# Hybrid encoder trunk on one core: the gate of the last conv block made among the third block's taps, rotations and row evictions dealt between the last block's taps

### What does this kernel compute?

```python
h = x * (1.0 + sc_a) + sh_a                    # scale and shift from c
proj = h @ w_in                                # (T, 1024) @ (1024, 2560)
q, k, v, u = jnp.split(proj, [512, 1024, 1536], axis=-1)
q = _partial_rope(q, pos)                      # 16 of each 64 columns are rotated
k = _partial_rope(k, pos)
o = attention(q, k, v)                         # two softmax maps a head, RMS norm a head
u_a, u_g = jnp.split(u, 2, axis=-1)
glu = u_a * jax.nn.sigmoid(u_g)                # the gate, 512 channels
cv = causal_depthwise_conv(pad(glu), conv_w) + conv_b     # 31 taps a channel
cv = jax.nn.silu(_layer_norm(cv, conv_ln_g, conv_ln_b))   # statistics over the 512 channels
mix = jnp.concatenate([o, cv], axis=-1) @ w_out
x = _layer_norm(ALPHA * x + g_a * mix, ln1_g, ln1_b)
x = _layer_norm(ALPHA * x + g_f * moe(x * (1.0 + sc_f) + sh_f), ln2_g, ln2_b)
```

### What does the change do?

VectorE: block 3's gate stands inside block 2's taps, behind tap 16. Four of the ten rotations stand inside block 3's taps, behind taps 3, 8, 13 and 18. ScalarE: the wait for `conv_done` ahead of the row evictions is gone, and block 3's nine scalings come three at a time behind the first three row evictions, where they used to come ahead of all. The steps of the conv statistics stand one or two iterations later in the projection loop. `scaled`, `pool_sum` and `odd_sum` lie in a stretch of `ring` of their own, and `new_conv` lies where `sig` was. GpSimd's load of the cached keys no longer waits for `conv_done`. No instruction is added or taken out.

```diff
-        new_conv = ring[:, o + 1024 + 2 * NTOK:o + 1024 + 2 * NTOK + 1024].rearrange("p (b c) -> p b c", b=2)
+        new_conv = ring[:, o + 1024:o + 2048].rearrange("p (b c) -> p b c", b=2)
+        conv_at = o + 1024 + 2 * NTOK
...
-        scaled = [ring[:, at:at + CW] for at in (o - 4096 - 1024 + n * CW for n in range(3))]
-        pool_sum = scaled[2]
-        odd_sum = ring[:, o - 600:o - 600 + CW]
+        scaled = [ring[:, conv_at + n * CW:conv_at + (n + 1) * CW] for n in range(2)]
+        pool_sum, odd_sum = (ring[:, conv_at + n * CW:conv_at + (n + 1) * CW] for n in (2, 3))
159.80:163.00 gpsimd
                 pool.wait_ge(ada_mm, 3 * (l + 1))
-                pool.wait_ge(conv_done, 4 * (l + 1))
                 pool.dma_start(cache_k_row[:, :, :],
159.80:163.00 scalar
+                def scale_taps(j, first, last):
+                    act.wait_ge(glu_done, 4 * l + j + 1)
+                    for w in range(first, last):
+                        n = (4 * l + j) * POOL_TAPS + w
+                        if n >= 2:
+                            act.wait_ge(tap_added, n - 1)
+                        c = DVE_TAPS + w
+                        A(scaled[n % 2], glu[:, j, c:c + CW], ACT.Copy,
+                          scale=cols[:, 64 + TAPS * j + c:65 + TAPS * j + c]).then_inc(tap_scaled, 1)
...
-                act.wait_ge(conv_done, 4 * (l + 1))
+                    if j < 3:
+                        scale_taps(j, 0, POOL_TAPS)
...
+                    if i < 3:
+                        scale_taps(3, 3 * i, 3 * i + 3)
...
-                    if i == TILES - 1:
+                    if i == TILES + 1:
                         for j in range(4):
                             act.wait_ge(centred, 4 * l + j + 1)
...
-                    if i == TILES + 2:
+                    if i == TILES + 3:
                         act.wait_ge(conv_stat_mm, 2 * l + 2)
159.80:163.00 vector
+                def gate(j):
                     dve.wait_ge(sig_done, 4 * l + j + 1)
...
+                def rotate(i):
                     t, r = i % TILES, ROWS[i % TILES]
                     dve.wait_ge(proj_act, pr_per * l + i + 1)
...
+                for j in range(4):
+                    if j < 3:
+                        gate(j)
...
+                        if j == 2 and w == 16:
+                            gate(3)
+                        if j == 3 and w % 5 == 3:
+                            rotate(w // 5)
...
+                for i in range(4, 2 * TILES):
+                    rotate(i)
+                    if i == TILES:
                         dve.wait_ge(conv_stat_mm, 2 * l + 1)
...
-                    if i == TILES + 3:
+                    if i == TILES + 4:
                         dve.wait_ge(conv_std, l + 1)
159.80:163.00 tensor
-                    if i == TILES - 2:
+                    if i == TILES:
                         pe.wait_ge(conv_done, 4 * (l + 1))
...
-                    if i == TILES + 1:
+                    if i == TILES + 2:
                         pe.wait_ge(squared, 4 * (l + 1))
```

More of the change, by code:

```diff
@@ L135, in build @@
         out_row = ring[:, o:o + 512]
[L137 to L139 removed]
+        scaled = [ring[:, conv_at + n * CW:conv_at + (n + 1) * CW] for n in range(2)]
+        pool_sum, odd_sum = (ring[:, conv_at + n * CW:conv_at + (n + 1) * CW] for n in (2, 3))
+        assert conv_at + 4 * CW <= SLOTS * CHUNK_W
         assert o + 512 <= SLOTS * CHUNK_W
@@ L985, in _ @@
                     ins.then_inc(ht_dve, 1)
-                for j in range(4):
+                def gate(j):
                     dve.wait_ge(sig_done, 4 * l + j + 1)
@@ L991, in _ @@
                                     ALU.mult).then_inc(glu_done, 1)
+                def rotate(i):
+                    t, r = i % TILES, ROWS[i % TILES]
+                    dve.wait_ge(proj_act, pr_per * l + i + 1)
+                    src = qk_row[0:r, i % 2, :].rearrange("p (g c) -> p g c", g=8)
+                    cos = rope[0:r, t, 0:16].unsqueeze(1).to_broadcast([r, 8, 16])
+                    sin = rope[0:r, t, 16:32].unsqueeze(1).to_broadcast([r, 8, 16])
+                    V.tensor_tensor(rope_t[0:r, 0, :, :], src[:, :, 0:16], cos, ALU.mult)
+                    V.tensor_tensor(rope_t[0:r, 1, :, 0:8], src[:, :, 8:16], sin[:, :, 0:8], ALU.mult)
+                    seq(V.tensor_tensor(rope_t[0:r, 1, :, 8:16], src[:, :, 0:8], sin[:, :, 8:16], ALU.mult))
+                    V.tensor_tensor(src[:, :, 0:16],
+                                    rope_t[0:r, 0, :, :], rope_t[0:r, 1, :, :], ALU.add).then_inc(proj_rope, 1)
+                    dve.wait_ge(proj_rope, rope_per * l + i + 1)
+                for j in range(4):
+                    if j < 3:
+                        gate(j)
                     dve.wait_ge(glu_done, 4 * l + j + 1)
```

21 lines of the change are left out of this document (removed).

### What did one profiled run look like?

How to read it: one execution, slowest core, us unless ns; L and a number is a source line. 1 busy time by engine, 2 the same in 40 slices (tenths; PEclk the granted TensorE clock), 3 DMA queues, 4 the chain that set the end, 5 groups by cost and what they waited for, 6 DMA issues and landing times.

```text
span 1769.9 us, 31378 instructions
## 1 busy us (share of the span) xinstructions
PE 1289.0 (73%) x12095; PEld 705.0 (40%) x12095; DVE 724.8 (41%) x1371; ACT 431.2 (24%) x998; POOL 467.8 (26%) x470
## 2 busy tenths in 40 slices
PE   3995898779638887884279589786973888678710
PEld 1452444434515554452144244443452554344400
DVE  1499425633342221121939962364334222122146
ACT  1323124510103222222223212452010222122210
POOL 0246011127311111112416430212550111111134
PEclk9897998979669999998679799897975999899965
DMA  9783220040457889879735502104125875993951
GB/s 339 253 307 128 75 74 18 21 178 36 161 193 302 327 324 384 319 280 401 265 127 190 190 28 75 60 12 162 56 84 234 327 301 225 408 360 112 384 170 53
DMA packets 114231, 351.50 MB, mean 199 GB/s; under 512 B 8814, under 2 KB 9240, under 8 KB 114126
## 3 DMA queue, kind: packets, MB, share of 16 engines
q1 hardware_dynamic: 95294, 290.80, 43.2%
q0 software_dynamic: 14272, 46.85, 7.3%
q10 hardware_dynamic: 4560, 12.46, 2.1%
HBM read 320.80 MB, written 29.28 MB: 198 GB/s over the span
## 4 chain that ended last, share of the span: by engine, by line
PE 46%; DVE 29%; DMA 14%; issue 4%; ACT 3%; POOL 2%; DVEq 1%; POOLq 1%; SPq 0%; ACTq 0%
PE pair L1624 14%; PE pair L1573 8%; PE pair L1435 6%; DVE reg_m L1003 6%; DMA reg_m<-h_scratch,slot_now 6%; DVE ring L1003 5%; PE pair L1635 5%; DMA ring<-in_w_down 2%; PE pair L1416 2%; DMA ring<-in_w_gate 2%; PE pair L1532 2%; DVE reg_m L1331 1%; DVE reg_m L1334 1%; PE pair L1524 1%; DVE row_max L1041 1%
## 5 line engine op out<-in xcount | busy, mean ns | idle before, releaser
L1624 PE MATMUL pair<-ring,reg_m 128*32 128x256 f32 x4672 | 274.3, 393 | 67.8 <-DVE reg_m L1299 45.5
L1624 PEld LDWEIGHTS pair<-ring,reg_m 128*32 128x32 f32 x4672 | 157.8, 114 | 180.7 <-issue 93.7
L1304 DVE TENSOR_TENSOR reg_m<-reg_m,pair 128x128 f32<-128x128 f32 x95 | 27.3, 287 | 399.7 <-ACT reg_m L869 399.7
L1435 PE MATMUL pair<-ring,reg_w 128*128 128x512 f32 (+1 forms) x352 | 160.3, 611 | 39.2 <-DVE ring L990 39.2
L877 ACT ACTIVATE reg_m<-pair 32x256 f32<-32x256 f32 x380 | 142.6, 375 | 178.8 <-PE pair L1635 120.2
L666 POOL COPY slot_now<-slot_token 128x1 int32 (+1 forms) x66 | 12.2, 185 | 536.8 <-DVE reg_m L1299 426.0
L1635 PE MATMUL pair<-ring,reg_m 128*32 128x256 f32 x2336 | 134.6, 380 | 17.3 <-DVE reg_m L1308 17.3
L1573 PE MATMUL pair<-ring,reg_m 128*128 128x512 f32 (+1 forms) x320 | 141.8, 604 | 0.0
L1416 PE MATMUL pair<-reg_w,ring 128*128 128x512 f32 x256 | 119.0, 620 | 2.9 <-issue 2.9
L563 POOL TENSOR_TENSOR ring<-ring 128x606 f32<-128x606 f32 x64 | 114.6, 1790 | 5.0
L1435 PEld LDWEIGHTS pair<-ring,reg_w 128*128 128x128 f32 (+1 forms) x352 | 64.6, 188 | 123.2 <-issue 122.8
(11 more groups left out here) (301 smaller groups left out, 1667.9 us busy)
## 6 DMA issues: line engine op xcount, KB each, us to landing
ring<-in_w_gate SPq DMA_DIRECT2D x18, 2048.0 KB, 9.7
ring<-in_w_up SPq DMA_DIRECT2D x18, 2048.0 KB, 13.0
ring<-in_w_down SPq DMA_DIRECT2D x18, 2048.0 KB, 11.2
ring<-in_w_ada SPq DMA_DIRECT2D x14, 2048.0 KB, 13.0
reg_w<-in_w_gate SPq DMA_DIRECT2D x14, 2048.0 KB, 11.3
reg_w<-in_w_up SPq DMA_DIRECT2D x14, 2048.0 KB, 11.6
reg_w<-in_w_down SPq DMA_DIRECT2D x14, 2048.0 KB, 11.6
reg_w<-in_w_ada SPq DMA_DIRECT2D x10, 2048.0 KB, 16.9
```

The source lines that it names most:

```text
L1435: ins = mm(bank(i % 4)[0:r, :], h_t[:, k, COL[t]:COL[t] + r], by_k(s)[:, k, :], start=(k == 0), stop=(k == KD - 1))
L1624: ins = mm(bank(b)[q * TILE:(q + 1) * TILE, 0:2 * P].rearrange("p (s c) -> p s c", s=2), tok_t[b][:, k, :], both[:, :, c:c + P], start=(k ...
```

### How long did it take before?

| | |
|---|---|
| median of 3 runs | 1778.05 us (1776.77 to 1786.42) |
| the profiled execution, its own time | 1771.62 us |
| its span, first to last instruction | 1769.9 us |
| PE busy | 1289.0 us, 73% |
| DVE busy | 724.8 us, 41% |
| POOL busy | 467.8 us, 26% |
| ACT busy | 431.2 us, 24% |
| mean granted TensorE clock | 0.873 |

### Did it help?

The kernel now needs 1.7% less time.

The changed kernel takes 1752.64 us (median of 4 runs, 1747.44 to 1756.51), the kernel before on the same chip 1777.41 us (4 runs, 1775.12 to 1786.42). The medians differ by 24.8 us. The ratio of the runs is 0.983, 95% interval 0.9802 to 0.9858, so it is faster by 1.7%, 30 us of 1777 (25 to 35 by the interval). The forecast had 28.5 us. Both stand inside the forecast's range. (In the diff of the change, a line that begins with `159.80:163.00` only names the engine whose code follows.)

What follows compares the result with a forecast made beforehand. No engine bounded the whole; stages take turns, VectorE bounding the conv stage. Layer 0's 15.1 us and layer 1's 13.4 us, together 28.5 us, off the 1778.05 us median gave 1749.5 us; the range was 1738 to 1766 us.

Steps and rivals of the forecast that it cites:

- The start of the projections: Block 3's gate, moved behind tap 16 of block 2, starts 6.04 us earlier in layer 0, 6.05 us in layer 1.
- The stall and the clock: TensorE's waits before the first turn, 5.92 and 5.87 us, go; full clock behind them gives 3.15 and 1.5 us.
- Block 3 late by 4.5 us, slack 8.8 us: VectorE's last sum of block 3 comes 4.5 us later, but 8.8 us before the first average, so nobody waits.
- rival B: Dealt groups and rotations slow VectorE through all of block 3; first average waits 6.7 us a layer, 1762.9 us; chance 0.08.
- The end of the projections: Later reciprocal and product still end 0.9 us before SiLU's table load; `q_pad` is ready 2.3 us before the scores.
- Rival D: Scalings waiting for GpSimd's adds hold ScalarE's evictions; slower, 1792 us if a group takes 14 us; chance 0.05.
- Rival C: Transfers bound the expert stage and take the gain back: 1778 us, or about 1764 for one layer; chance together 0.11.
- So the streaming stage moves as a whole, and I carry all of it.: Behind the projections: expert weights are held back by the program, not time, so all 28.5 us reach the end.

### Why was the prediction right, point by point?

- **The start of the projections, 6.04 and 6.05 us.** Measured 6.05 in both layers. It reaches the end only with the dealing: alone it gives nothing.
- **The stall and the clock, 9.07 and 7.37 us.** Measured 9.65 and 8.04. The waits came as worked out, and the terms of the clock within 0.2 us: from the start of the first turn to the end of tile 3, start to start, the layers gave 3.0 and 1.3 us for 3.15 and 1.5. The 0.6 us more is in the first three tiles, 22.32 us for 22.88 and 22.25 us for 22.92, where I had taken nothing. In the seventeen layers of this study with the gate moved and a gap of 3.4 to 15 us they took 22.2 to 23.9 us, so this term wanders by over 1 us by itself. So does the term of layer 1: tile 3 there took 7.09 us in before's profile and 8.77 us in that of before with the addition held. The gap itself was 8.31 us in layer 0, not the 12.5 us that I had named, because TensorE ended its own sums of block 3 4.2 us later against VectorE's gate of block 2 in this execution; in five others with the gate behind tap 16 it was 9.5 to 12.7 us. In layer 1 it was 14.62 us. None of it changed the rest.
- **Block 3 late by 4.5 us, slack 8.8 us (against rival B).** 4.3 us and 8.3 us. The 1.90 us for an even tap beside an add is a mean over five, and the first of them, 1.29 us, began ahead of the first add; the other four took 2.05 us and the odd ones between them 1.84 us, so that a pair cost about what I had put. Under the rule of the Trainium skill's GPSIMD Engine Reference, section Key points, I had put all four rotations at 2.3 times their length; only the last instruction of two of them slowed, by 1.15 and 0.95 us.
- **The end of the projections.** Forecast 0.9 and 2.2 to 2.3 us of cover, found 0.8 and 2.1.
- **Rival D, ScalarE's queue.** The fourth eviction, feared late, came 0.1 us behind the turn of tile 1, which frees its half of `qk_row`, and the adds of a group took 3.7 to 5.3 us against the 12 from which it decides.
- **Rival C, taken back behind the projections.** Its mechanism, the transfers of the expert stage, did nothing in layer 0 (0.8 us over its two stretches); in layer 1 that stage was 3.4 us longer, and over all fourteen profiles it wanders between 336.6 and 343.0 us with no link to the change.
- **The step that was missing: "So the streaming stage moves as a whole, and I carry all of it."** I had asked of attention only when it starts, not what runs beside it. GpSimd's addition is released by a transfer that is issued when the last scores are made and lands 10.4 to 11.8 us later, within some tenths of a microsecond of VectorE's last combine. In before's profile it met it in layer 1 and missed it in layer 0; in the changed kernel's it met it in both, and in the repetition of the same code in one. The forecast's 28.5 us is 31 us with the addition held; without, the medians differ by 24.8 us on one chip and 34.3 us on another.
- **What was luck.** The forecast carried its gain through a stage whose length it had not looked at. That the medians came out near it all the same rests in part on this stage costing both kernels a similar toll: by the ratios, holding the addition gives 0.4% in before, and 0.5 and 0.2% against the two runs of the changed kernel.

The Trainium skill, page SBUF — State Buffer, section Who interferes with whom, says that GpSimd and a VectorE `tensor_scalar` in a two-port mode shut each other out for a whole instruction, the later one waiting. The four TENSOR_SCALAR rows of 64x320 agree: each ended 0.17 to 0.18 us behind the end of the addition's usual 7.10 us. Whether they ran in such a mode no run shows. This rule was at hand before the forecast, for a row that the forecast never looked at.

### What carries over to other kernels?

A stall that is moved must be followed through every later meeting point in the producer's order. Here gate, rotations and statistics were three queues to the same engine, and moving one or two gave 0%, 0.8% and 0.6% where all gave 1.7 to 2% (the three kernels have the gate, the dealing with the statistics, and the gate with the dealing); each further step of the gate found the next one (sigmoid, first rotation, second rotation). And before a gain is carried through a later stage, look there for long GpSimd instructions that a transfer releases beside short VectorE ones on the path. One wait, which puts such an instruction behind the stage, gave 0.4% in the kernel before (interval 0.25 to 0.59%), about as much in the changed one, and made the stage's length repeat.

### What did the runs show of the hardware that was not expected?

- How long VectorE is held by the addition depends on VectorE's instruction. A TENSOR_SCALAR of 64x320 that starts beside it, from 0.02 us ahead of it to 0.39 us behind, ended 7.27 to 7.28 us after the addition's start in all four cases. A SCALAR_TENSOR_TENSOR of the same size ended 4.84 to 4.89 us after it in six cases and 5.0 us in one, while the addition still had over 2 us to go. The words "fully blocks" in that section of the Trainium skill fit the first alone. A TENSOR_SCALAR of 64x1 that started 0.02 to 0.22 us behind the addition took its usual 0.20 us in four cases, and a TENSOR_TENSOR of 64x512 that started 4.7 us behind it its usual 0.68 us. Why the SCALAR_TENSOR_TENSOR comes free earlier was not tried.
- A gap on TensorE can cost clock behind it, but its length alone doesn't tell: behind 0.86 us, and behind none, the three tiles took 20.8 us, with the clock granted at 1.00 in the first 3.2 us. Behind 1.75 us they took 20.84 us once, at 1.00, and 22.24 us once, at 0.56, though TensorE had run at 1.00 ahead of both gaps. Behind 3.4 us and more they never took under 22.2 us.
